# Transposing DMAs moved from ScalarE's queue to SyncE's, with first-layer work and gate weight loads reordered

### What does this kernel compute?

```python
D_MODEL, BATCH, SEQ, DEPTH, D_FF = 1024, 16, 2048, 2, 2816   # inputs are float32

def conformer_conv(z, conv_w, conv_b, ln_g, ln_b, w_pw):      # 384 channels
    a, gate = jnp.split(z, 2, axis=-1)
    y = a * jax.nn.sigmoid(gate)                              # GLU
    y = causal_depthwise_conv(y, conv_w) + conv_b             # width 31
    y = jax.nn.silu(layer_norm(y, ln_g, ln_b))
    return y @ w_pw

def reference(x, ...):
    for l in range(DEPTH):
        h = rms_norm(x, norm1_g[l])
        z = h @ w_in[l]                                       # 1792 columns
        ya = conformer_conv(za, ...)                          # 768 of them
        yb = spatial_gating(zb, ...)                          # 768: u, v; mixing in chunks of 128
        yc = multiscale_pool(zc, ...)                         # 256: means over 2, 4, 8, 16 positions
        x = x + jnp.concatenate([ya, yb, yc], axis=-1) @ w_out[l]
        h = rms_norm(x, norm2_g[l])
        gate, up = jnp.split(h @ w_gate_up[l], 2, axis=-1)
        x = x + (jax.nn.silu(gate) * up) @ w_down[l]
    return rms_norm(x, final_g)
```

### What does the change do?

Every transposing DMA (`h_move`) leaves ScalarE's program and stands in SyncE's: those of the second norm behind the moves of the convolution's results, those of the next layer's first norm at the end of the layer. Of the three gate/up ring loads, one stays ahead of the second norm's 1/rms values and two come after the transposing DMAs have landed. In the first sequence all scalings of the first norm are ScalarE's. For the very first layer GpSimd issues the second halves of the first three blocks of y pieces (`y_quarter`), VectorE makes all Toeplitz expansions, the loads of `w_uvz` come earlier, and two Toeplitz loads go ahead of the last y move.

```diff
--- before.py
+++ after.py
@@ -255,6 +255,8 @@
     d_wo = Count(nc, "dma_wo", values, 16 * 3)
     d_wf = [Count(nc, "dma_wfold%d" % i, values, 16) for i in range(2)]
     d_p = [Count(nc, "dma_p%d" % i, values, 16 * (16 if i < NJ - 1 else 8)) for i in range(NJ)]
+    d_pq = [Count(nc, "dma_p_first%d" % i, values, 16 * 8) for i in range(NJ - 1)]
+    d_p0 = [Count(nc, "dma_p_lead%d" % i, values, 16 * 8) for i in range(NJ - 1)]
     d_ph = Count(nc, "dma_p_half", values, 16 * 8)
     d_ct = [Count(nc, "dma_ct%d" % i, values, 16 * 16) for i in range(NJ)]
     d_toe = [Count(nc, "dma_toe%d" % i, values, 16) for i in range(NTOE)]
@@ -294,7 +296,7 @@
         return 8 if tag[0] == 2 else 4
 
     def hb_on_act(tag, tc):
-        return tc % 2 == 1
+        return tag[1] == 0 or tc % 2 == 1
 
     def conv_at(s, l, j, kind, i):
         table = CONV_AT_FIRST if s == 0 and l == 0 else CONV_AT
@@ -431,7 +433,11 @@
             i = group("cv", s, l, n)
             if n == 0:
                 for j in range(NJ):
-                    e.wait_ge(d_p[j].sem, d_p[j].at(s, l))
+                    if s == 0 and l == 0 and j < NJ - 1:
+                        e.wait_ge(d_p0[j].sem, d_p0[j].at(s, l))
+                        e.wait_ge(d_pq[j].sem, d_pq[j].at(s, l))
+                    else:
+                        e.wait_ge(d_p[j].sem, d_p[j].at(s, l))
                 e.wait_ge(d_ph.sem, d_ph.at(s, l))
                 e.wait_ge(gp_.sem, gp_.at("pad", s, l))
             for half in range(2):
@@ -632,7 +638,10 @@
         def glu(s, l, tc):
             j, q = tc // 4, tc % 4
             if q == 0:
-                if j >= 2:
+                if j >= 2 and s == 0 and l == 0:
+                    e.wait_ge(d_p0[j - 2].sem, d_p0[j - 2].at(s, l))
+                    e.wait_ge(d_pq[j - 2].sem, d_pq[j - 2].at(s, l))
+                elif j >= 2:
                     e.wait_ge(d_p[j - 2].sem, d_p[j - 2].at(s, l))
                 elif j == 0 and prev_of(s, l) is not None:
                     e.wait_ge(pe_.sem, pe_.at("dn", *prev_of(s, l), LASTC, NTC - 1, 1))
@@ -817,9 +826,8 @@
                 if first and tc < 2:
                     for n in ((8,), (10, 12))[tc]:
                         taps_put(1, n)
-                if first and tc < 13 and tc != 6:
-                    n = tc if tc < 6 else tc - 1
-                    expand(n // 3, n % 3)
+                if first:
+                    expand(tc // 4, tc % 4)
                 if first and tc == 6:
                     pv_put(1)
             for j in range(NJ):
@@ -938,12 +946,6 @@
             e.wait_ge(dv_.sem, dv_.at("bank", "dn", s, l, LASTC, tc, 1))
             square((1, s, l + 1) if l + 1 < L else (3, s, 0), tc)
 
-        def h_move(tag, tc):
-            j, q = tc // 4, tc % 4
-            e.wait_ge(dv_.sem, dv_.at("hb", tag, tc))
-            e.dma_start(out=hT[:, j, :, q * 128:(q + 1) * 128], in_=hb_of(tag, tc)[:], transpose=True).then_inc(
-                d_h[tc % 8].up(tag, tc), 16)
-
         def sig(s, l, tc):
             e.wait_ge(pe_.sem, pe_.at("g", s, l, tc))
             if tc >= 2:
@@ -1036,21 +1038,8 @@
                              scale=pvc(l, PV_LNG + c), bias=pvc(l, PV_LNB + c)).then_inc(
                     BK.free("act", "YA", s, l, j, c), 1)
 
-        def expand(r):
-            if r == 0:
-                e.wait_ge(dv_.sem, dv_.at("stg0"))
-                e.wait_ge(dv_.sem, dv_.at("bank", "ck", 0, 12))
-            elif r == 1:
-                e.wait_ge(gp_.sem, gp_.at("stg1"))
-            elif r >= 2:
-                e.wait_ge(d_tw[r % 2].sem, d_tw[r % 2].at(r - 2))
-            e.activation(out=stg[r % 2][96:128, :, :, 96:128],
-                         in_=ck[0][96:128, :, 24 * r:24 * r + 24].rearrange("p (s t) g -> p g s t", t=32),
-                         func=AF.Copy).then_inc(ac_.up("xp", r), 1)
-
         def toe_write(r):
-            e.wait_ge(dv_.sem, dv_.at("xp", r, 2))
-            e.wait_ge(ac_.sem, ac_.at("xp", r))
+            e.wait_ge(dv_.sem, dv_.at("xp", r, 3))
             e.dma_start(out=toe_d[0, 6 * r:6 * r + 6].rearrange("n p c -> p n c"),
                         in_=stg[r % 2][:].rearrange("p (n g) s t -> p n (g s t)", g=4)).then_inc(
                 d_tw[r % 2].up(r), 16)
@@ -1082,39 +1071,41 @@
             if first:
                 sq_first(s, 0)
                 sq_first(s, 1)
+                hb_act(t1, 0)
+                sq_first(s, 2)
                 hb_act(t1, 1)
-                sq_first(s, 2)
                 sq_first(s, 3)
+                hb_act(t1, 2)
+                taps_put(1)
                 hb_act(t1, 3)
-                taps_put(1)
                 sq_first(s, 4)
                 taps_put(3)
                 taps_put(5)
                 sq_first(s, 5)
-                hb_act(t1, 5)
+                hb_act(t1, 4)
             for tc in range(NTC):
                 sig(s, l, tc)
-                if by_dma(t1) and tc < 3:
-                    h_move(t1, 13 + tc)
                 if l == 0:
                     nt = tc + (6 if first else 7)
                     if nt < NTC:
                         sq_first(s, nt)
-                        if hb_on_act(t1, nt):
-                            hb_act(t1, nt)
+                    if first and nt - 1 < NTC:
+                        hb_act(t1, nt - 1)
+                    if not first and nt < NTC and hb_on_act(t1, nt):
+                        hb_act(t1, nt)
                 if first and tc < 2:
                     for n in ((7, 9), (11,))[tc]:
                         taps_put(n)
-                if first and tc in (2, 5, 9, 12):
-                    expand((2, 5, 9, 12).index(tc))
-                if first and tc in (3, 6, 10, 13):
-                    toe_write((3, 6, 10, 13).index(tc))
+                if first and tc in (4, 8, 12):
+                    toe_write(tc // 4 - 1)
                 if tc == 14:
                     prep_s(s, l)
                     if s == 0 and not late_fold(s, l):
                         prep_w(s, l)
             if s == 0 and not late_fold(s, l):
                 fold_w(s, l)
+            if first:
+                toe_write(3)
             for j in range(NJ):
                 uvz(s, l, j)
             ya_put(s, l, 0)
@@ -1124,14 +1115,10 @@
             for tc in range(NTC):
                 e.wait_ge(dv_.sem, dv_.at("bank", "wo", s, l, tc, 1))
                 square(t2, tc)
-                if tc >= 3:
-                    h_move(t2, tc - 3)
                 if tc in (4, 8):
                     cn_apply(s, l, tc // 4 + 1)
                 if tc % 4 == 2 and tc + 2 < NTC:
                     ya_put(s, l, tc // 4 + 1)
-            for tc in range(13, NTC - 1):
-                h_move(t2, tc)
             nx = next_of(s, l)
             n = 0
             hist = []
@@ -1147,24 +1134,18 @@
                     e.activation(out=tt_[n % 2][:], in_=bank[BK("gate", s, l, f, j)][:], func=AF.Silu).then_inc(
                         BK.free("act", "gate", s, l, f, j), 1)
                     n += 1
-                    if n == 1:
-                        h_move(t2, NTC - 1)
                     if l + 1 < L and s == 0 and 4 <= n - 1 < 28:
                         expand_later(n - 5)
                     if ci == LASTC:
                         slot = 4 * j + f - f0
                         if slot >= 4:
                             last_square(s, l, slot - 4)
-                        if l + 1 < L and slot >= 7:
-                            h_move((1,) + nx, slot - 7)
                         if l + 1 == L and nx is not None and slot >= 9:
                             sq_first(s + 1, slot - 9)
                             if hb_on_act((1,) + nx, slot - 9):
                                 hb_act((1,) + nx, slot - 9)
             for tc in range(12, NTC):
                 last_square(s, l, tc)
-                if l + 1 < L:
-                    h_move((1,) + nx, tc - 3)
     def gpsimd_engine(e):
         def rstd(tag, tc):
             kind = tag[0] % 3
@@ -1214,6 +1195,12 @@
                 m, h = g // 2, g % 2
                 e.dma_start(out=wpl[64 * h:64 * h + 64, m, 64 * h:64 * h + 64], in_=w_pool_d[l, g]).then_inc(
                     d_wpl.sem, 16)
+
+        def y_quarter(s, l, j, b):
+            e.wait_ge(dv_.sem, dv_.at("bank", "a", s, l, 4 * j + 3))
+            if b == 2:
+                d_pq[j].up(s, l)
+            y_pieces(e, j, (b,), d_pq[j].sem)
 
         def y_half(s, l):
             e.wait_ge(dv_.sem, dv_.at("bank", "a", s, l, NTC - 1))
@@ -1255,6 +1242,7 @@
         e.tensor_copy(out=identb[:], in_=identF[:]).then_inc(gp_.up("identb"), 1)
         for tc in range(4, NTC):
             x_load(e, 0, tc)
+        load_win_uvz(0, 0)
         e.memset(stg[1][:].rearrange("p g s t -> p (g s t)").bitcast(F32), 0.0).then_inc(gp_.up("stg1"), 1)
         e.memset(mhalf[:], -0.5).then_inc(gp_.up("mhalf"), 1)
         e.memset(onesb[:], 1.0).then_inc(gp_.up("onesb"), 1)
@@ -1267,19 +1255,15 @@
```

(47 more changed lines are left out.)

### What did one profiled run look like?

How to read it: one execution, slowest core, us unless ns; L and a number is a source line. 1 busy time by engine, 2 the same in 40 slices (tenths; PEclk the granted TensorE clock), 3 DMA queues, 4 the chain that set the end, 5 groups by cost and what they waited for, 6 DMA issues and landing times.

```text
span 2759.3 us, 39791 instructions; the slowest of 8 cores (2746.7 to 2759.3 us)
## 1 busy us (share of the span) xinstructions
PE 2663.4 (97%) x14004; PEld 1305.8 (47%) x14004; DVE 1192.4 (43%) x1935; ACT 729.5 (26%) x1236; POOL 393.7 (14%) x622
## 2 busy tenths in 40 slices
PE   5798999999999999999989999999999999999998
PEld 3463444444455444444446544444445644444443
DVE  5456331324636613233464752332344473323146
ACT  4435633010334410101253431011023252010103
POOL 6303100000200300000152220000011031000001
PEclk8999999999999999999999999999999999999999
DMA  7748735221443872321363476222124384232203
GB/s 195 167 134 140 138 66 91 39 31 24 74 100 109 135 107 38 47 39 16 92 205 85 93 127 94 39 31 39 16 47 94 104 126 74 31 54 39 31 16 122
DMA packets 331916, 224.05 MB, mean 81 GB/s; under 512 B 180624, under 2 KB 289996, under 8 KB 330956
## 3 DMA queue, kind: packets, MB, share of 16 engines
q0 software_dynamic: 129280, 103.69, 24.8%
q1 hardware_dynamic: 97686, 86.29, 10.8%
q10 hardware_dynamic: 104758, 31.53, 6.0%
HBM read 231.53 MB, written 35.13 MB: 97 GB/s over the span
## 4 chain that ended last, share of the span: by engine, by line
PE 88%; issue 3%; SPq 2%; POOL 2%; ACTq 1%; DMA 1%; ACT 1%; DVE 1%; POOLq 0%; DVEq 0%
PE bank L349 76%; PE bank L503 7%; SPq L316 2%; PE bank L424 2%; PE bank L444 2%; PE bank L445 2%; ACTq L944 1%; DMA x_sb<-x 1%; POOL rsd L1175 1%; DVE x_sb L740 1%; POOL hb L1193 0%; DMA toe<-toe_scratch 0%; POOL hbA L1193 0%; PE bank L484 0%; PE bank L359 0%
## 5 line engine op out<-in xcount | busy, mean ns | idle before, releaser
L349 PE MATMUL bank<-hT,ring 128*128 128x512 bf16 x5632 | 1225.4, 379 | 0.0
L349 PEld LDWEIGHTS bank<-hT,ring 128*128 128x128 bf16 x5632 | 550.9, 98 | 663.6
L871 DVE TENSOR_TENSOR act<-t,bank 128x512 bf16<-128x512 f32 x352 | 242.1, 688 | 914.3 <-PE bank L349 894.5
L349 PE MATMUL bank<-wd,act 128*128 128x512 bf16 x2816 | 619.4, 380 | 3.6 <-DVE act L871 3.6
L740 DVE TENSOR_TENSOR x_sb<-x_sb,bank 128x512 f32<-128x512 f32 x640 | 435.8, 686 | 321.1 <-PE bank L349 248.0
L1147 ACT ACTIVATE t<-bank 128x512 f32<-128x512 f32 x352 | 209.6, 596 | 1307.6 <-PE bank L349 1285.8
L349 PEld LDWEIGHTS bank<-wd,act 128*128 128x128 bf16 x2816 | 275.9, 98 | 337.0 <-issue 6.1
L503 PE MATMUL bank<-w_out_sb,hT 128*128 128x512 bf16 x1024 | 231.6, 387 | 18.8 <-ACT hT L1035 18.7
L349 PE MATMUL bank<-w_ag,hT 128*128 128x384 bf16 x1024 | 183.1, 339 | 7.4 <-DVE yst L641 7.4
L1239 POOL DMA_DIRECT2D ring<-w_gate_up x88 | 77.1, 890 | 780.9 <-PE bank L349 780.6
L503 PEld LDWEIGHTS bank<-w_out_sb,hT 128*128 128x128 bf16 x1024 | 100.8, 100 | 142.5 <-issue 30.8
(11 more groups left out here) (136 smaller groups left out, 1479.7 us busy)
## 6 DMA issues: line engine op xcount, KB each, us to landing
ring<-w_gate_up POOLq DMA_DIRECT2D x88, 512.0 KB, 7.6
toe<-toe_scratch SPq DMA_DIRECT2D x96, 256.0 KB, 2.9
wd<-w_down POOLq DMA_DIRECT2D x12, 1536.0 KB, 11.5
out<-ost SPq DMA_DIRECT2D x32, 512.0 KB, 2.9
x_sb<-x SPq DMA_DIRECT2D x20, 512.0 KB, 5.7
w_ag<-w_in POOLq DMA_DIRECT2D x4, 1536.0 KB, 28.3
x_sb<-x POOLq DMA_DIRECT2D x12, 512.0 KB, 30.6
w_uvz<-w_in POOLq DMA_DIRECT2D x8, 768.0 KB, 23.4
```

The lines of the kernel that those rows point to most:

```text
L349: ins = e.matmul(out, a, b, start=(n == 0), stop=(n == len(pairs) - 1))
L871: e.tensor_tensor(out=act[:, f - f0, j * NT:(j + 1) * NT], in0=tt_[n % 2][:], in1=bank[BK("up", s, l, f, j)][:], op=ALU.mult).then_inc(BK. ...
```

### How fast was the old version?

| what | value |
|---|---|
| time, median of 3 runs | 2767.63 us (2762.62 to 2768.08) |
| the profiled execution: time; span of its slowest core | 2760.9 us; 2759.3 us |
| TensorE matmuls busy | 2663.4 us, 97% of the span |
| VectorE, ScalarE, GpSimd busy | 1192.4, 729.5, 393.7 us |
| mean granted TensorE clock | 0.979 to 0.983 of full speed by core |
| transposing DMAs on ScalarE's queue | 96, median 2.7 to 2.8 us from issue to landing |
| span 0 to 160 us: TensorE busy, granted clock | 116.60 us, 0.88 |

### What did the forecast say?

The prediction took TensorE as the bound, its matmuls filling nearly the whole span. Gaps of 31 us plus 5 for the clock minus 6 for new waits gave 30 us off 2767.6, so 2737 us, range 2719 to 2756.

### Faster or slower?

Change in run time: -1.3%.

The changed kernel takes 2731.73 us against 2767.86 us (medians of four executions each). One of the four of each kernel (3219.81 and 3069.47 us) was slow, with one die at a lower granted clock, and the ratio, of the other three, is 0.9874 with a 95% interval of 0.9852 to 0.9897: faster, by 28 to 41 us. The forecast was 2737 us, 2719 to 2756.

The account below looks back on a forecast made before the run.

Parts of the forecast that it names:

- the first layer's scalings: First layer: with all sixteen scalings on ScalarE, 11 of the 12.5 us that transposes wait for scalings are gained.
- the output projection: Output projection: with transposes on SyncE and two gate loads held back, about 15 of 18.7 us waiting for silus go.
- layer 1's input projection: Input projection: of 7.4 us waiting behind GLU products, partly from ScalarE stuck at layer 1's entry, 5 us go.
- the clock: Two stretches around the first sequence's transitions, granted clock 0.87 and 0.91: shorter gaps might return 5 us.
- new waits: 6 us set against the gain: stalled transposing DMAs hold up SyncE, later its y pieces; last Toeplitz write two steps later.
- The slower case: Four transitions: stalls move onto SyncE, gate and up wait some 10 us each, about 2777 us; chance of slower 0.06.

### Why was the prediction right in the total and wrong in three of its steps?

The forecast was 30 us less by this sum: 11 from the first layer's scalings, 15 from the output projection, 5 from layer 1's input projection, 5 from the clock, and 6 against for new waits. The median time fell by 36 us, from 2767.9 to 2731.7, ratio 0.9874 (0.9852 to 0.9897); the profiled executions, on which the accounts by stage below rest, lie 29 us apart.

**The main cause.** The output projection alone gave 27.4 us where all stages together gave about 29 (median of eight cores, four projections: 70.8, 62.3, 61.8 and 61.7 us before, 57.3 us each after). Before, GpSimd issued six gate/up loads of 512 KB just before ScalarE issued the transposing DMAs of the second norm between its silus; the last landed 31 us later. In the first projection one issue took 8.5 us where 1.2 us is usual (4.2 to 4.4 us the longest in the other three, on the same core), although the tile to be moved was ready. Silus came late, TensorE waited 16 to 19 us for them by core over the four projections, and it then ran part of its matmuls at the lower clock. Both conditions, the transposes in ScalarE's program and the loads beside them, are shown, each by a kernel of its own. With only the transposes moved to SyncE the four stages took 57.3 us each although the transposes still stalled (single ones 5 us); with only the second and third ring load held back, the transposes still in ScalarE's program, they took 57.7, 57.3, 57.3 and 57.3 us and the longest issue in the first projection was 3.5 us. Either alone gives all of it or all but 0.4 us. What inside the DMA path makes an issue wait behind loads in flight no run here shows.

**First layer, said 11 us: right in size, but made up otherwise.** The forecast was 11 of 12.5 us of waits for the scalings of the first norm, all of them moved to ScalarE. TensorE begins the second part of the input projection (the columns after the conv branch's) 10.8 us earlier. By medians of eight cores its idle time in the first part fell by 9.7 us (15.8 to 6.1) and its busy time by 4.6 us (57.4 to 52.8), with the granted clock there up from 0.90 to 0.95 of full speed; against this the first part starts 3.1 us later (36.1 against 33.0 us), since TensorE's very first wait, for VectorE, grew from 14.2 to 17.1 us. The forecast had neither the clock's gain in this layer nor the later start. The scalings alone, in the kernel before, brought 8.2 us and left the first wait at 14.2 us; the other parts were not separated.

**Output projection, said 15 of 18.7 us: right mechanism, too small a term.** All of the waiting went, and the busy time of these matmuls fell as well, from 231.6 to 223.7 us, since their mean length went from 387 to 379 ns. On core 1 the granted clock from 205 to 285 us rose from 0.94 to 1.00 of full speed, full speed being the 2.4 GHz level: before, a gap of 7.6 us for a silu, from 241.5 us on, had preceded 10 us at the lower level, 1.2 GHz (244.6 to 254.9 us). 18.7 + 7.9 = 26.6 us is close to the 27.4 by stage. The 5 us set apart for the clock, for the stretches around the first sequence's transitions, belong to this term and were too few. The forecast also counted the two parts of the change together, without asking whether one would do; they are substitutes.

**Layer 1's input projection, said 5 us won: wrong in sign.** The reasoning was that ScalarE, stuck behind a transposing DMA, made the GLU products late, and that SyncE could carry the stall. The first half was so: before, one issue held ScalarE for 10.81 us and TensorE waited 4.64 us, and this wait went. The second half failed: the stages grew by 4.8 and 4.4 us. SyncE isn't idle there: behind the transposes it issues 48 y pieces (small DMAs that carry the GLU products to the convolution's layout), some 0.66 us each (31.48 us for 48), which free VectorE's two staging buffers. With the transposes, and some small loads of biases, ahead of them the pieces began at 744.65 us, though the first products were ready at 727.86 us; VectorE waited 18.62 us for a buffer and TensorE 10.29 us for VectorE. With only the transposes of layer 1's first norm put back into ScalarE's program the stages were 54.5 and 43.1 us as before and the kernel took 2722.5 us, 9 us less than the changed one. The forecast had this wait in its list ("later its y pieces"), but within 6 us for all new waits: the net loss measures 9.2 us, where a gain of 5 and a cost of 6 had been set down, so the step is off by some 8 us.

**The slower case, stalls moving with the transposes onto SyncE and reaching gate and up.** The stalls did move, but they stayed out of the gate stage: the four gate, up and down stages last 455.8, 463.3, 455.8 and 456.0 us, within 0.2 us of before. The harm came at the other use of SyncE's queue, the y pieces.

By the Trainium skill, page DMA: Bandwidth & Descriptors, section "Issuing engines are not separate DMA queues", DMAs from ScalarE, SyncE and GpSimd run on the same 16 DMA engines and interleave, and another issuer saves only its sequencer's time, "which is usually small relative to the DMA itself". The first half agrees with the run that moved only the transposes: they still stalled on SyncE, up to 5.3 us in the first projection. The second half doesn't fit this case: the sequencer's time was 8.5 us for one issue in the first projection, and moving it off ScalarE was worth as much as holding back the loads.

So the total was met by luck, because errors offset each other: the output projection gave about 7 us more than its term and the clock's together (27.4 against 20), and layer 1 took about 8 us more than was set down.

### What carries over to other kernels?

A DMA issue is work of the engine that issues it, and under load it can take many times its usual length: look up its longest, not its median, and ask what else that engine owes to the critical engine just then. Before moving it to another queue, name what stands behind it there, with its slack; and when a stall has two necessary causes, expect the whole gain from either remedy, not the sum. Count a gap in TensorE with the slower matmuls after it (here 18.7 us of waits came with 7.9 us of longer matmuls).

### What did the runs show of the hardware that was not expected?

One transposing DMA of a 128 x 1024 bf16 tile takes the same time to issue on both queues, 1.23 us on ScalarE's and 1.22 us on SyncE's (medians of 64), and lands in 2.8 us. The longest issue is also alike: 10.8 us on ScalarE's queue in the kernel before, 11.9 us on SyncE's in the changed one. Both fell at the entry of layer 1 and began less than 4 us after GpSimd had started to issue the three loads of `w_out`; landings took up to 17.2 and 18.4 us. In the first output projection the longest issue on ScalarE's queue was 8.5 us with six loads of 512 KB issued beside it and 3.5 us with two.

At the start VectorE's cast of 128 x 192 elements ended 0.1 us after GpSimd's memset of 128 x 3072 elements before, and 0.3 us after it in the changed kernel, on all eight cores and wherever between 10.6 and 12.5 us the cast had begun; the memset ended at 13.1 and at 15.8 us. No run shows what ties them.
